# One product of 512 columns for two of 256 in the merge gates' fills, and an addition of the bank's halves on VectorE

**Profiler page.** The page is one execution under the profiler, slowest core; times in us unless marked ns, Lnnn a source line. Parts: engine busy times, 40 slices in busy tenths (PEclk is TensorE's granted clock), DMA queues, the critical chain, the costliest instruction groups (busy, mean ns, idle before and its releaser), DMA issues.

```text
span 350.6 us, 5219 instructions; the slowest of 8 cores (341.6 to 350.6 us)
## 1 busy us (share of the span) xinstructions
PE 310.3 (88%) x2022; PEld 262.6 (75%) x2022; DVE 219.5 (63%) x454; ACT 168.7 (48%) x313; POOL 28.5 (8%) x31
## 2 busy tenths in 40 slices
PE   4019997898999999999999989899999998899991
PEld 3019997865646667757998768788899998899791
DVE  2677785647367889992578576628665423755844
ACT  3236225777156673733652655506535615533512
POOL 0000000000000000000000111100000000477132
PEclk9999899699999999999999989999999999999998
DMA  7997919987587399200437250066162489353303
GB/s 213 313 333 282 319 45 270 321 293 283 168 266 273 104 282 322 86 1 2 121 121 224 82 177 2 0 223 198 62 206 81 196 230 306 124 225 117 141 0 120
DMA packets 17276, 62.48 MB, mean 178 GB/s; under 512 B 1970, under 2 KB 2404, under 8 KB 16996
## 3 DMA queue, kind: packets, MB, share of 16 engines
q1 hardware_dynamic: 16692, 60.78, 52.8%
q10 hardware_dynamic: 560, 1.38, 1.5%
HBM read 61.10 MB, written 1.05 MB: 177 GB/s over the span
## 4 chain that ended last, share of the span: by engine, by line
PE 61%; DVE 16%; DMA 9%; ACT 8%; issue 3%; POOL 2%; SPq 0%; POOLq 0%; DVEq 0%; ACTq 0%
PE bank L541 15%; PE bank L543 15%; PE bank L542 14%; PE bank L649 7%; DMA ada_scale<-in_ada_t 5%; DVE w_lo L1164 3%; DMA xr_raw<-in_x_rows 2%; DMA w_raw<-in_w_panels 2%; DVE xt_lo L1030 2%; ACT w_hi L1529 1%; PE bank L578 1%; DVE ada_scale L986 1%; ACT squares L1505 1%; POOL m_lo L517 1%; ACT xt_hi L1498 1%
## 5 line engine op out<-in xcount | busy, mean ns | idle before, releaser
L1164 DVE TENSOR_TENSOR w_lo<-w_raw,w_hi 128x1024 fp32r<-128x1024 f32 x52 | 62.8, 1232 | 43.3 <-ACT w_hi L1529 43.1
L1529 ACT ACTIVATE w_hi<-w_raw 128x1024 fp32r<-128x1024 f32 x52 | 53.5, 1052 | 10.2 <-DMA w_raw<-in_w_panels 10.1
L541 PE MATMUL bank<-h_hi,w_hi 128*128 128x256 f32 (+1 forms) x192 | 56.3, 293 | 0.1
L542 PE MATMUL bank<-h_lo,w_hi 128*128 128x256 f32 (+1 forms) x192 | 54.7, 285 | 0.0
L543 PE MATMUL bank<-h_hi,w_lo 128*128 128x256 f32 (+1 forms) x192 | 54.7, 285 | 0.0
L541 PE MATMUL bank<-wkz_hi,xt_hi 128*128 128x272 f32 x96 | 31.7, 331 | 19.9 <-DVE xt_lo L1030 19.7
L541 PEld LDWEIGHTS bank<-h_hi,w_hi 128*128 128x128 f32 x192 | 36.7, 191 | 1.1 <-issue 0.8
L542 PEld LDWEIGHTS bank<-h_lo,w_hi 128*128 128x128 f32 x192 | 36.7, 191 | 0.3 <-issue 0.2
L543 PEld LDWEIGHTS bank<-h_hi,w_lo 128*128 128x128 f32 x192 | 36.7, 191 | 0.0
L541 PEld LDWEIGHTS bank<-wkz_hi,xt_hi 128*128 128x128 f32 x96 | 20.6, 215 | 21.4 <-DVE xt_lo L1030 18.0
L542 PE MATMUL bank<-wkz_lo,xt_hi 128*128 128x272 f32 x96 | 30.3, 316 | 0.0
(11 more groups left out here) (248 smaller groups left out, 674.9 us busy)
## 6 DMA issues: line engine op xcount, KB each, us to landing
w_raw<-in_w_panels SPq DMA_DIRECT2D x52, 512.0 KB, 6.5
xt_raw<-in_x_cols SPq DMA_DIRECT2D x12, 512.0 KB, 12.4
xr_raw<-in_x_rows SPq DMA_DIRECT2D x12, 512.0 KB, 6.3
gate_tiles<-in_ada_t SPq DMA_DIRECT2D x8, 512.0 KB, 8.1
ada_shift<-in_ada_t SPq DMA_DIRECT2D x3, 1024.0 KB, 14.7
ada_scale<-in_ada_t SPq DMA_DIRECT2D x2, 1024.0 KB, 13.8
xt_raw_more<-in_x_cols SPq DMA_DIRECT2D x4, 512.0 KB, 6.9
h_raw<-in_x_own SPq DMA_DIRECT2D x1, 1280.0 KB, 8.0
```

The lines of the kernel that those rows point to most:

```text
L541: mm(o, a_hi, b_hi, start=start, stop=False)
L542: mm(o, a_hi, b_lo, start=False, stop=False)
L1164: V.tensor_tensor(w_lo[:, r], w_raw[:, r], w_hi[:, r].bitcast(F32), ALU.subtract).then_inc(w_ready, 1)
L1529: A(w_hi[:, q % RING], w_raw[:, q % RING], ACT.Copy).then_inc(w_hi_ready, 1)
```

**Starting point.**

| what | value |
|---|---|
| time, median of 3 runs | 351.18 us (349.94 to 351.89) |
| the profiled execution's own time | 352.38 us |
| its span on the slowest core (core 6) | 350.6 us; all cores 341.6 to 350.6 us |
| granted TensorE clock, mean of core 6 | 0.976 |
| PE busy | 310.3 us (88%), 2022 products |
| VectorE (DVE) busy | 219.5 us (63%) |
| ScalarE (ACT) busy | 168.7 us (48%) |
| PE / VectorE / ScalarE busy, 240 to 262 us | 21.67 / 15.61 / 10.78 of 22.00 us |
| PE / VectorE / ScalarE busy, 262 to 298 us | 34.87 / 15.71 / 17.15 of 36.00 us |
| chain that ended last | PE 61%, DVE 16%, DMA 9%, ACT 8% |

**Computes.**

```python
h = rms_norm(x, g_norm) * (1.0 + scale[:, None, :]) + shift[:, None, :]
proj = h @ w_in
qa, ka, va, ga, qb, kb, vb, gb, za, zm = split_columns(proj)
...                      # ya: windowed attention, yb: gated linear attention
merge = jax.nn.sigmoid(zm).reshape(b, s, N_BRANCHES, D_MODEL)
merged = merge[:, :, 0, :] * (ya @ w_br_a) + merge[:, :, 1, :] * (yb @ w_br_b)
out = merged @ w_out
return x + gate[:, None, :] * out          # and a last rms_norm
```

**Modification.** The two parts of the own columns, `h_lo` and `h_hi`, become the halves of one buffer. In a zm fill, the weight's high part is multiplied by both in one product of 512 columns, low part into the left half of the bank and high part into the right; the weight's low part by the high part of the columns is added in the left half, as a product of 256. VectorE adds the two halves of the bank into the gate's buffer and frees the bank; ScalarE's tanh then works in place in that buffer and waits for VectorE.

```diff
-    h_lo = place("h_lo", [P, KB, NTH], F32R, at=h_at)
-    h_hi = place("h_hi", [P, KB, NTH], F32R)
+    h_both = place("h_both", [P, 2, KB, NTH], F32R, at=h_at)
+    h_lo, h_hi = h_both[:, 0], h_both[:, 1]
...
+            def side_by_side(name, panel, c0, first, last_fill):
+                cols = slice(c0, c0 + P)
+                def step(o, k, wh, wl, st, sp_):
+                    def small():
+                        return mm(o[:, 0:NT], wl[:, cols], h_hi[:, k, -NT:], start=False, stop=sp_, skip_group_check=True)
+                    def both():
+                        return mm(o[:].rearrange("p (a n) -> p a n", a=2), wh[:, cols], h_both[:, :, k, -NT:], start=st, stop=sp_, skip_group_check=True)
+                    if sp_:
+                        small()
+                        return both()
+                    both()
+                    return small()
+                return fill(name, panel, ALL, first, last_fill, step)
...
                 elif kind == "zm":
-                    transposed(name, P_ZM[n // 4], (n % 4) * P, h_hi, h_lo, NT, n % 4 == 0, n % 4 == 3)
+                    side_by_side(name, P_ZM[n // 4], (n % 4) * P, n % 4 == 0, n % 4 == 3)
...
             # VectorE
                 if n == 0:
-                    for m in (14, 15):
-                        dve.wait_ge(frees(("zm", m)), freed(("zm", m)))
+                    dve.wait_ge(merge_gates, 16)
...
+            def gate_halves(n):
+                name = ("zm", n)
+                o = full(name)
+                V.tensor_reduce(out=gate_of(n), in_=o[:].rearrange("p (a n) -> p n a", a=2), op=ALU.add, axis=AX.X).then_inc(frees(name), 1)
...
             gate_output(0)
+            gate_halves(0)
             splits(("zm", 0))
             y_low(3)
             update_state(1)
+            gate_halves(1)
             splits(("zm", 1))
             gate_output(1)
             normalise_output()
             for n in range(2, 16):
+                gate_halves(n)
                 splits(("zm", n))
...
             # ScalarE
             def merge_gate(n):
                 panel, b = n // 4, n % 4
-                dst = (gate_a, gate_b)[panel % 2]
-                A(dst[:, 4 * (panel // 2) + b, :], full(("zm", n))[:, :NT], ACT.Tanh, scale=0.5).then_inc(frees(("zm", n)), 1)
+                dst = (gate_a, gate_b)[panel % 2][:, 4 * (panel // 2) + b, :]
+                act.wait_ge(frees(("zm", n)), freed(("zm", n)))
+                A(dst, dst, ACT.Tanh, scale=0.5).then_inc(merge_gates, 1)
```

More of the change, by code:

```diff
@@ L144, in build @@
     h_raw = place("h_raw", [P, KB, NTH])
-    h_lo = place("h_lo", [P, KB, NTH], F32R, at=h_at)
-    h_hi_at = cursor[0]
-    h_hi = place("h_hi", [P, KB, NTH], F32R)
+    h_both = place("h_both", [P, 2, KB, NTH], F32R, at=h_at)
+    cursor[0] = h_at + size_of([P, 2, KB, NTH])
+    h_lo, h_hi = h_both[:, 0], h_both[:, 1]
     own_rows = place("own_rows", [P, TB, D], at=h_at)
@@ L277, in build @@
         w_hi_ready w_ready w_used
-        cum_full decay_ready kb_ready vT_full v_ready gate_tanh
+        cum_full decay_ready kb_ready vT_full v_ready gate_tanh merge_gates
         scores_full scores_read negmax probs_ready ptrans_full ptrans_read pv_full y_scaled
@@ L291, in build @@
      w_hi_ready, w_ready, w_used,
-     cum_full, decay_ready, kb_ready, vT_full, v_ready, gate_tanh,
+     cum_full, decay_ready, kb_ready, vT_full, v_ready, gate_tanh, merge_gates,
      scores_full, scores_read, negmax, probs_ready, ptrans_full, ptrans_read, pv_full, y_scaled,
@@ L1395, in final_norm, with gate_of @@
                 V.tensor_scalar(product[:, i, 0:OUT_SPLIT], product[:, i, 0:OUT_SPLIT], y, None, ALU.mult).then_inc(result_ready, 1)
+            def gate_of(n):
+                panel, b = n // 4, n % 4
+                return (gate_a, gate_b)[panel % 2][:, 4 * (panel // 2) + b, :]
+            def gate_halves(n):
+                name = ("zm", n)
+                o = full(name)
+                V.tensor_reduce(out=gate_of(n), in_=o[:].rearrange("p (a n) -> p n a", a=2), op=ALU.add, axis=AX.X).then_inc(frees(name), 1)
             def v_windows():
```

**Estimate beforehand.** PE was taken to bound the gates' stretch (34.87 of 36.00 us busy). Delays of 0.9 + 3.0 + 0.7 = 4.6 us, plus 1 us, less 1.3 us, gave about +4 us: 355.0 us, range 351.3 to 359.0.

**Outcome.** Run time went up by 1.7%.

The changed kernel takes 357.25 us (median of 4 runs, 355.04 to 358.32); the kernel before, run beside it, 351.11 us. The ratio is 1.0174, with a 95% interval of 1.0123 to 1.0226: about 6.1 us slower.

The account below looks back on a forecast made before the run.

Parts of the forecast that it names:

- PE saves 1.3 us: In the gates' fills, a k goes from 0.36 to 0.35 us on PE, 1.3 us less over 128.
- The state update comes 0.9 us later, and PE waits for it: After the first fill, VectorE's addition pushes the next w_lo and the state update by some 0.9 us; PE waits.
- The third fill's bank is added only behind branch B's norm, and PE stands 3.0 us: VectorE adds the third fill's bank until about 261.1 us; the fifth fill needs it at 258.1, so PE stands 3 us.
- The last quarter's w_lo is 0.7 us late for the fifth fill: The last quarter's w_lo follows by way of tanh and w_hi (until 263.9 us), about 0.7 us too late.
- Later delays of banks, an estimated 1 us: Where y_low and pairs of splits delay a bank later in the gates, an estimated 1 us more.
- Nothing behind gives it back: Behind the gates' stretch, nothing gives back the loss of about 4 us.
- The strongest way to the other side: VectorE's order bends less: branch B's norm ends before the fifth fill needs the bank; only PE's saving is left, 350 us.

**Why the prediction was right in direction, and which of its terms was too small.**

The change joins two of three products per block of the gates' fills into one of 512 columns and has VectorE add the bank's halves before ScalarE's tanh. It was forecast to take 355.0 us (351.3 to 359.0), about 4 us more; it takes 357.25 us, 6.1 us more (ratio 1.0174, 1.0123 to 1.0226).

The main cause is that the addition ties VectorE and ScalarE into one serial chain that is longer than PE's fills. After each fill VectorE adds (0.61 us to the next step), ScalarE does the tanh (0.42) and only then the high part of the next weights (w_hi, 0.96), and only then can VectorE do their low part (w_lo, 1.23), before it can free the next bank. Two things show it. With the high parts of the weights put ahead of the tanh on ScalarE and nothing else changed, the gates' stage (from PE's first product of the gates to its first of the branches' projections) fell from 57.8 us to between 51.2 and 53.4 us over the cores of two runs; the kernel before has 51.3 us. The work on VectorE was the same. And the eight fills from the fifth to the thirteenth take, on the median core, 24.2 us before and 26.1 us changed, still 26.1 us when each joined product is made two of 256 again, and 23.5 us with the weights ahead of the tanh: PE's products don't set that time, the handing over does.

Point by point:

- **PE saves 1.3 us.** Nearly right. A block takes 0.35 for 0.36 us; with the joined product and no addition the stage was 0.85 us shorter (50.42 for 51.27 us). Leaving out the times that PE stood, by the distances between its products, it is 1.0 us. Under the addition it counts for nearly nothing: with the three products put back and the addition kept the stage was 57.88 us, 0.1 us longer.
- **The state update comes 0.9 us later, and PE waits for it.** Right: PE's wait there went from 0.27 to 1.08 us, 0.8 us more.
- **The third fill's bank is added only behind branch B's norm, and PE stands 3.0 us.** Right as a reading: the wait is 2.73 us, and some 3.0 by the distances between the products around it. But this wait isn't what the kernel pays for. With the norm moved behind two more additions this wait went, and the stage was only 0.6 us shorter, because the chain of VectorE and ScalarE carries on without PE and makes it wait elsewhere.
- **The last quarter's w_lo is 0.7 us late for the fifth fill.** Too large: 0.28 us, where the kernel before already had about 0.2 in that place.
- **Later delays of banks, an estimated 1 us.** This is the step that failed, the term that was too small: it measured about 3.5 us. PE's waits there are 0.28, 1.32, 0.28 and 0.60 us in the trace, 2.5 us in all, and the distances between its products, which are longer than the waits say, give the 3.5 us. It was put in as an allowance, not read. The terms for a better sum were at hand, most of them in the trace before: a panel of four fills costs VectorE and ScalarE, now in series, four additions, three tanhs and w_his in the way and four w_los, 4 x 0.65 + 3 x (0.42 + 0.96) + 4 x 1.2 = 11.5 us, and up to 1.6 us more of y_low (the low parts of the branches' outputs, VectorE's too), where PE needs 4 x 8 x 0.35 = 11.2 us. That is a stage bound by another chain, and not single delays. The forecast, a sum of separate delays, came out within its range, but the largest of them, 3.0 us, gave back only 0.6 us when it was taken away.
- **Nothing behind gives it back.** Right: from the branches' first product to the end it is 54.5 us before and 54.7 us after.

The sum by what was measured, on the slowest core of each kernel: what the distances between PE's products exceed the usual ones by is 8.9 us for 1.5 us before, so 7.5 us more (rounded), less 1.0 us on the products: 6.5 us, the growth of the stage.

The Trainium skill, "PSUM — Partial Sum Buffer", "Engine vs sequencer instructions", says that ScalarE's and VectorE's queues are strict FIFO. The traces agree: the third fill is full before 255.3 us, and its addition waits until 257.27 us behind the norm's 3.4 us; and a mere reordering of ScalarE's list gave back 4.4 to 6.5 us of the stage.

The strongest way to the other side was that branch B's norm ends before the fifth fill needs the bank, and only PE's saving is left, about 350 us. It did not come with this order. With both lists reordered, w_hi ahead of the tanh and the norm behind the additions of the third and fourth fill, the stage was 49.6 us on the four cores where PE never stood, and the kernel took 349.80 and 350.43 us; that this beats the kernel before isn't shown.

**What to carry to other kernels.**

When a step is put between a full bank and its reader, follow both engines' lists as one: if A waits for B and B's next work for A again, add up a whole turn of the two and compare it with the time that PE needs for as many fills. Put first, on each engine, what the other one will wait for and what needs nothing from it (here the weights' high part before the tanh). A late transfer then holds up the reader too, so look at when the data come in. Don't size a stage by its largest wait: here one of 2.7 us was worth 0.6 us while the chain behind it stayed, and at least 1.6 us once that chain was short.

**What the runs showed of the hardware.**

- At a granted clock of 1.00, the product behind a float32r one of 256 columns starts 0.12 us after it, and behind one of 512 columns 0.23 us, each with a weight load of its own: joining two saves about 0.01 us.
- PE's stops cost more than their brackets say. The product at 260.12 us is followed after 0.55 us where 0.12 is usual, and the bracket says 0.28; the product behind a stop then starts its follower about 0.1 us late (0.34 for 0.23 us behind 258.01 us). That lateness alone also stands without a stop, at the stage's first product (0.34 us behind 240.73 us), which follows products of another shape.
- The addition, which reads the two halves of a bank element by element in turn, took 0.68 us for 512 columns, as long as the product of a gate and branch B's output over 512 columns took in the kernel before (0.69 us). The Trainium skill, "VectorE: DVE Perf Modes", "The perf-mode tier table", has tensor_reduce at the plain rate only; these rows are in line with it, and no run here tries another rate.
- The stops are alike on all cores: the wait before the fifth fill is 2.69 to 2.73 us on all eight, though they reach it at times 5.9 us apart.
